# Splitting the mixer's first weight piece into the third buffer, merges first, and ring slots in order of use

### Which function is being tuned?

```python
n1 = _rmsnorm(h, g_mix[i])
z = n1 @ w_in[i]                                   # q,k,v | u,v | two branch gates
y_att = att.reshape(B, S, ATT_OUT_W) @ w_att_out[i]
y_gm = _spatial_gating(u_raw, v_raw, ...) @ w_gmlp_out[i]
gates = jax.nn.sigmoid(gate_logits.reshape(B, S, N_BRANCH, D))
merged = gates[:, :, 0] * y_att + gates[:, :, 1] * y_gm
h = h + merged @ w_out[i]
h = h + _moe(_rmsnorm(h, g_moe[i]), ...)           # top 4 of 32 experts, clamped SwiGLU
ple_gate = jax.nn.sigmoid(_rmsnorm(h, g_ple[i]) @ w_ple_gate[i])
h = h + ple_gate * (p[i] @ w_ple_proj[i])
return _rmsnorm(h, g_final)
```

### Which lines change?

The piece W_WO is split into the third buffer pair, right after W_GM + 1 and before W_GM + 2, the last piece of the gated MLP; both engines place it there, and `turn_of` swaps the two in the counts that TensorE waits on. W_WO + 3 follows it in the third pair, and W_WO + 1 and W_WO + 2 take the alternating pairs. VectorE has no split between W_GM + 2 and the merges any more; the low half of the merged rows of the first token block is made in two parts, with the last merge and the split of W_WO + 1 between them. The temporary `gated` of the merges moves from a ring slot to `stage`. TensorE's waits for the second half of the first block's split rows, ahead of `mixers_out(1, 0)`, go away (the wait for the counts of 4 stays, one step later). The tensors under the ring are laid out again, so that the slots are filled in the order 0 to 8, and each of the nine first chunks waits for the matching count.

```diff
--- before.py
+++ after.py
@@ -61,9 +61,11 @@
 TURN = 8
 
 RAW = 3
-SCRATCH = 6
-
-ORDER = [5, 6, 7, 3, 4, 8, 0, 1, 2]
+RAW_AT = (3, 4, 0)
+SCRATCH = 1
+THIRD = 8
+
+ORDER = [0, 1, 2, 3, 4, 5, 6, 7, 8]
 TURNS = ORDER[6:8] + ORDER[0:6]
 SPARE = ORDER[8]
 PIECE = 2048
@@ -94,23 +96,23 @@
         def split(name, shape):
             return until_moe.enter_context(nc.sbuf_tensor(name, shape, F32R))
 
+        def other(name, slots):
+            until_moe.enter_context(nc.sbuf_tensor(name, [P, slots, SLOT], F32))
+
+        other("load2", 1)
+        g_hi, g_lo = split("g_hi", [P, 6, T]), split("g_lo", [P, 6, T])
+        a_hi, a_lo = split("a_hi", [P, 2, T]), split("a_lo", [P, 2, T])
+        other("heads", 1)
+        other("loads01", 2)
         w_hi, w_lo = split("w_hi", [P, 2, PIECE]), split("w_lo", [P, 2, PIECE])
         x_hi, x_lo = split("x_hi", [P, 2 * D]), split("x_lo", [P, 2 * D])
-
-        until_moe.enter_context(nc.sbuf_tensor("loads", [P, RAW, SLOT], F32))
-        g_hi, g_lo = split("g_hi", [P, 6, T]), split("g_lo", [P, 6, T])
-        a_hi, a_lo = split("a_hi", [P, 2, T]), split("a_lo", [P, 2, T])
-        until_moe.enter_context(nc.sbuf_tensor("heads", [P, SLOT], F32))
         third_hi, third_lo = split("third_hi", [P, PIECE]), split("third_lo", [P, PIECE])
     with ExitStack() as after_moe:
         def ending(name, shape, dt=F32R):
             return after_moe.enter_context(nc.sbuf_tensor(name, shape, dt))
 
-        ending("spare_slots", [P, RAW, SLOT], F32)
-        pg_lo1 = ending("pg_lo1", [P, 2, PIECE])
+        pg_split = [(ending(f"pg_hi{k}", [P, 2, PIECE]), ending(f"pg_lo{k}", [P, 2, PIECE])) for k in range(2)]
         xq_hi, xq_lo = ending("xq_hi", [P, 2 * D]), ending("xq_lo", [P, 2 * D])
-        pg_split = [(ending("pg_hi0", [P, 2, PIECE]), ending("pg_lo0", [P, 2, PIECE])),
-                    (ending("pg_hi1", [P, 2, PIECE]), pg_lo1)]
     ring = sb("ring", [P, RING, SLOT])
     h = sb("h", [P, TB, D])
     xn = sb("xn", [P, TB, D])
@@ -144,9 +146,9 @@
     qkT = scratch[:, 3072:6144].rearrange("p (c t) -> p c t", c=12)
     vsb = scratch[:, 6144:7680].rearrange("p (b n) -> p b n", b=TB)
     prob = stage[:, 0:1536].rearrange("p (b g s) -> p b g s", b=2, g=GROUPS)
-    small = ring[:, SCRATCH + 2, :]
+    small = ring[:, THIRD, :]
     wsT = small[:, 0:1536].rearrange("p (g i) -> p g i", g=GMG)
-    gated = small[:, 1536:2048]
+    gated = stage[:, 0:BLKN]
     probT = small[:, 2048:3584].rearrange("p (q n) -> p q n", q=2)
     vals = small[0:SLOTS_PER_GROUP, 2816:2816 + GROUPS * SKEW].rearrange("p (g u) -> p g u", g=GROUPS)
     gain_moe = xt[:, 0:D]
@@ -228,9 +230,13 @@
 
     def split_of(p, w):
 
-        if p == W_WO + 2:
+        if p in (W_WO, W_WO + 3):
             return (third_hi if w is w_hi else third_lo)[:, :]
-        return w[:, (W_WO if p == W_WO + 3 else p) % 2, :]
+        return w[:, (p - 1 if p > W_WO else p) % 2, :]
+
+    def turn_of(p):
+
+        return {W_WO: W_WO - 1, W_WO - 1: W_WO}.get(p, p)
 
     def halves(p, w):
 
@@ -243,7 +249,7 @@
 
     def early_slot(k):
 
-        return ring[:, RAW + k % RAW, 0:words(k)]
+        return ring[:, RAW_AT[k % RAW], 0:words(k)]
 
 
     pieces = [(k, w) for k in range(n_early) for w in range(0, words(k), PIECE)]
@@ -365,15 +371,16 @@
         for k in range(2 * LOADS):
             s = ORDER[k % RING]
             if k < RING:
-                if s < RAW:
+                if s == 0:
+                    sp.wait_ge(lo_ready, W_WO + 1)
+                elif s < 3:
+                    sp.wait_ge(piece_done, W_WO)
+                elif s < 5:
+                    sp.wait_ge(lo_ready, W_WO + 2 * (s - 2))
+                elif s < 7:
+                    sp.wait_ge(piece_done, W_WO + 3)
+                else:
                     sp.wait_ge(piece_done, len(pieces))
-                elif s < SCRATCH:
-                    last = max(n for n in range(n_early) if n % RAW == s - RAW)
-                    sp.wait_ge(lo_ready, first_piece[last + 1])
-                elif s < SCRATCH + 2:
-                    sp.wait_ge(piece_done, W_WO)
-                else:
-                    sp.wait_ge(piece_done, W_WO + 3)
             else:
                 sp.wait_ge(moe_free, TURN + k + 1 - RING)
             moe_load(s, k % LOADS, k // LOADS)
@@ -481,10 +488,10 @@
                 eng.wait_ge(first_in, 16)
             elif w == 0 or p == 1:
                 eng.wait_ge(early_in[k % RAW], 16 * (k // RAW + 1))
-            if p == W_WO + 2:
-                eng.wait_ge(merged_ready, 4)
+            if p == W_WO:
+                eng.wait_ge(mixed_done, 1)
             elif p >= 2:
-                eng.wait_ge(piece_done, p - 2 if p == W_WO + 3 else p - 1)
+                eng.wait_ge(piece_done, p - 2 if p > W_WO else p - 1)
             raw, hi = halves(p, w_hi)
             eng.activation(hi, raw, ACT.Copy).then_inc(hi_ready, 1)
 
@@ -595,8 +602,9 @@
             eng.wait_ge(y_read, k + 1)
             evac(G_GB + k, sig[:, k, :], BLKN, ACT.Sigmoid)
         high(W_GM + 1)
+        high(W_WO)
         high(W_GM + 2)
-        high(W_WO)
+        high(W_WO + 1)
 
         for b in range(TB):
             eng.wait_ge(mT_done, b + 1)
@@ -604,7 +612,6 @@
                 eng.activation(xh_tb[:, b, 4 * k:4 * k + 4, :].rearrange("p c t -> p (c t)"), bank(2 * b + k),
                                ACT.Copy).then_inc(mT_hi, 1)
             if b == 0:
-                high(W_WO + 1)
                 high(W_WO + 2)
         high(W_WO + 3)
 
@@ -734,9 +741,9 @@
 
         def low(p):
 
-            eng.wait_ge(hi_ready, p + 1)
-            if p >= 2 and p != W_WO + 2:
-                eng.wait_ge(piece_done, p - 2 if p == W_WO + 3 else p - 1)
+            eng.wait_ge(hi_ready, turn_of(p) + 1)
+            if p >= 2 and p != W_WO:
+                eng.wait_ge(piece_done, p - 2 if p > W_WO else p - 1)
             (raw, lo), (_, hi) = halves(p, w_lo), halves(p, w_hi)
             eng.tensor_tensor(lo, raw, hi.bitcast(F32), ALU.subtract).then_inc(lo_ready, 1)
 
@@ -859,6 +866,7 @@
                               g_hi[:, 2 * k:2 * k + 2, :].rearrange("p c t -> p (c t)").bitcast(F32),
                               ALU.subtract).then_inc(gT_ready, 1)
         low(W_GM + 1)
+        low(W_WO)
         low(W_GM + 2)
 
         def merge(k):
@@ -871,20 +879,20 @@
             eng.tensor_tensor(m, m, gated, ALU.add).then_inc(merged_ready, 1)
             eng.wait_ge(merged_ready, k + 1)
 
-        def merged_low(b):
-            for k in range(2):
+        def merged_low(b, half=None):
+            for k in (range(2) if half is None else (half,)):
                 eng.wait_ge(mT_hi, 2 * b + k + 1)
                 eng.tensor_tensor(xl_tb[:, b, 4 * k:4 * k + 4, :].rearrange("p c t -> p (c t)"), bank(2 * b + k),
                                   xh_tb[:, b, 4 * k:4 * k + 4, :].rearrange("p c t -> p (c t)").bitcast(F32),
                                   ALU.subtract).then_inc(mT_ready, 1)
 
-        low(W_WO)
         merge(0)
         merge(1)
         merge(2)
-        merged_low(0)
+        merged_low(0, 0)
         merge(3)
         low(W_WO + 1)
+        merged_low(0, 1)
         merged_low(1)
         low(W_WO + 2)
         low(W_WO + 3)
@@ -1074,8 +1082,8 @@
 
         def weights(p, n):
 
-            eng.wait_ge(hi_ready, p + 1)
-            eng.wait_ge(lo_ready, p + 1)
+            eng.wait_ge(hi_ready, turn_of(p) + 1)
+            eng.wait_ge(lo_ready, turn_of(p) + 1)
             return [split_of(p, v).rearrange("p (c n) -> p c n", n=n) for v in (w_hi, w_lo)]
 
 
@@ -1269,8 +1277,6 @@
         eng.wait_ge(mT_ready, 1)
         mixers_out(0, 0)
         merged_transposed(1)
-        eng.wait_ge(mT_hi, 2)
-        eng.wait_ge(mT_ready, 2)
         mixers_out(1, 0)
         eng.wait_ge(y_read, 8)
         eng.wait_ge(mT_hi, 4)
```

### What did one profiled run look like?

One profiled execution on the slowest core, in us unless ns is written; L12 is line 12 of the kernel. 1 busy time (PEld: TensorE's weight loads), 2 busy tenths in 40 slices (PEclk: granted clock), 3 DMA queues, 4 the chain that ended last, 5 costly groups with the idle time before them and its releaser, 6 DMA issues.

```text
span 1197.1 us, 12214 instructions
## 1 busy us (share of the span) xinstructions
PE 1101.6 (92%) x5040; PEld 506.6 (42%) x5040; DVE 293.1 (24%) x392; ACT 235.2 (20%) x308; POOL 29.4 (2%) x36
## 2 busy tenths in 40 slices
PE   6999998999999999989898989898989898989887
PEld 5987887733333333323232323232323232323235
DVE  4456576412111111102020202020211111111125
ACT  4554733201011010102010201020102010102033
POOL 1400000000000000000000000000000000000001
PEclk9999999899999999999999999999999999999989
DMA  9852446989999999999999999999999999999970
GB/s 309 285 211 106 164 153 237 424 359 429 427 428 426 427 428 428 429 428 429 429 429 429 429 429 428 427 429 429 427 429 429 429 429 429 426 426 428 428 321 36
DMA packets 37369, 449.53 MB, mean 376 GB/s; under 512 B 4191, under 2 KB 7931, under 8 KB 10620
## 3 DMA queue, kind: packets, MB, share of 16 engines
q1 hardware_dynamic: 35824, 444.89, 88.9%
q10 hardware_dynamic: 956, 2.36, 0.7%
q0 software_dynamic: 560, 1.86, 0.4%
HBM read 448.03 MB, written 1.07 MB: 375 GB/s over the span
## 4 chain that ended last, share of the span: by engine, by line
PE 54%; DMA 35%; DVE 8%; issue 2%; ACT 1%; DVEq 0%; SPq 0%; POOLq 0%; POOL 0%; ACTq 0%
DMA ring<-in_w_moe 34%; PE ps L1374 29%; PE ps L1071 5%; PE ps L1072 5%; PE ps L1073 5%; DVE work L1014 2%; DVE work L1010 2%; DVE work L1009 1%; PE ps L1434 1%; PE ps L1403 1%; PE ps L1346 1%; DVE stage L1018 1%; DMA ring<-in_w_in 1%; PE ps L1145 1%; PE ps L1315 1%
## 5 line engine op out<-in xcount | busy, mean ns | idle before, releaser
L1374 PE MATMUL ps<-ring,xt 128*64 128x512 f32 x2048 | 452.8, 595 | 49.4 <-DMA ring<-in_w_moe 49.4
L1374 PEld LDWEIGHTS ps<-ring,xt 128*64 128x64 f32 x2048 | 141.6, 137 | 353.2 <-issue 261.3
L1374 PE MATMUL ps<-ring,stage 128*64 128x512 f32 x1024 | 224.8, 597 | 0.3 <-DMA ring<-in_w_moe 0.3
L1009 DVE TENSOR_SCALAR work<-ps 128x512 f32<-128x512 f32 x32 | 22.0, 688 | 461.1 <-PE ps L1374 461.1
L1374 PEld LDWEIGHTS ps<-ring,stage 128*64 128x64 f32 x1024 | 72.2, 138 | 146.1 <-issue 144.9
L655 ACT ACTIVATE work<-work 128x512 f32<-128x512 f32 x32 | 20.2, 630 | 566.1 <-DVE work L1009 566.1
L1023 DVE TENSOR_TENSOR h<-h,ps 128x1024 f32<-128x1024 f32 x32 | 39.1, 1221 | 313.4 <-PE ps L1434 312.9
L741 DVE TENSOR_TENSOR w_lo<-ring,w_hi 128x2048 fp32r<-128x2048 f32 x30 | 71.6, 2386 | 60.8 <-ACT w_hi L489 60.8
L1071 PE MATMUL ps<-w_hi,x_hi 128*128 128x512 f32 (+1 forms) x168 | 65.3, 389 | 1.1 <-DVE w_lo L741 0.9
L1073 PE MATMUL ps<-w_lo,x_hi 128*128 128x512 f32 (+1 forms) x168 | 63.8, 380 | 0.0
L1072 PE MATMUL ps<-w_hi,x_lo 128*128 128x512 f32 (+1 forms) x168 | 63.8, 380 | 0.0
(11 more groups left out here) (190 smaller groups left out, 804.0 us busy)
## 6 DMA issues: line engine op xcount, KB each, us to landing
ring<-in_w_moe SPq DMA_DIRECT2D x192, 2048.0 KB, 31.9
ring<-in_w_in SPq DMA_DIRECT2D x10, 2048.0 KB, 8.0
ring<-in_w_out SPq DMA_DIRECT2D x2, 2048.0 KB, 7.2
ring<-in_w_ple_gate SPq DMA_DIRECT2D x2, 2048.0 KB, 35.1
ring<-in_w_in SPq DMA_DIRECT2D x3, 1024.0 KB, 10.1
ring<-in_w_gmlp_out SPq DMA_DIRECT2D x1, 2048.0 KB, 8.1
ring<-by_dist SPq DMA_DIRECT2D x1, 1536.0 KB, 10.5
h<-in_x SPq DMA_DIRECT2D x2, 512.0 KB, 4.7
```

The lines of the kernel that those rows point to most:

```text
L1009: eng.tensor_scalar(glu[:, s, :], bank(s), LIMIT, None, ALU.min).then_inc(glu_ready, 1)
L1374: last = eng.matmul(o[r, :], x[:, r], w[:, e, cw, n0:n0 + BLKN], start=False, stop=stop, skip_group_check=True)
```

### How long did it take before?

| | |
|---|---|
| time, median of 3 runs | 1195.83 us (1194.88 to 1199.17) |
| the profiled execution: its time, its span | 1198.92 us, 1197.1 us |
| PE busy | 1101.6 us (92%) |
| DVE busy, ACT busy | 293.1 us (24%), 235.2 us (20%) |
| DMA mean over the span | 376 GB/s, 449.53 MB |
| DMA in the middle slices of the MoE | 426 to 429 GB/s |

### What was expected?

The prediction took the DMA rate of the MoE's weight stream and TensorE's path through the mixer to the experts' start as the bounds. It summed 1195.8 - 4.9 = 1190.9 us, range 1187.5 to 1195.0.

### What happened to the run time?

Run time stayed within half a per cent, down by 0.37%.

| | before | changed |
|---|---|---|
| time, median | 1196.51 us (1194.41 to 1199.64, 16 runs) | 1192.91 us (1189.56 to 1194.52, 16 runs) |
| ratio, with 95% interval | | 0.9963 (0.9952 to 0.9974) |
| profiled execution: its time, its span | 1198.92 us, 1197.1 us | 1194.29 us, 1192.5 us |
| PE busy | 1101.6 us (92%) | 1099.8 us (92%) |
| DMA mean over the span | 376 GB/s | 377 GB/s |

A forecast was written before the change was run, and what follows sets the result against it.

The forecast's parts named there:

- TensorE's path to the experts: Through the mixer: its length sets when the experts start and the weight stream runs steadily; 4.9 us shorter.
- the first fill of the nine slots: Ring refill ahead of the experts: starts about 4 us earlier, had some 3 us to spare, should not undo the gain.
- The way to the other side: Before the experts: first chunks or router and gain loads delay them over 5 us, about 1197 us; no separate chance given.
- The term of the sum: Mixer's second piece: starts at about 200.4 us, 4.9 us earlier, and everything to the first freed chunk shifts alike.
- 0.6 us of waits: TensorE between about 193.7 us and the mixer's second piece: about 0.6 us of waits left with merges first.
- 6.1 us of work: TensorE in the same stretch, at full clock: 16 transposes about 2.0 us, 18 matmuls about 4.1 us.
- the start from 1195.8 us: Whole kernel: the time before the change, from which the predicted gain of 4.9 us was subtracted.

The follow-up runs named there:

- the first four experiments: Relaid slots alone, ratio 1.0002; two merges moved ahead of the split, 0.9995; third buffer with split held, 1.0006; first fill held, 1.0046; ratios to the kernel before.

### Why was the prediction right, and where its terms were off?

**What makes the kernel faster.** The main cause is that VectorE's merges of the two branches no longer wait behind the split of the mixer's first weight piece. Counted from the high part that ScalarE makes as soon as the gated MLP's second-last piece is multiplied (the mark in what follows), TensorE reached the transposes of h after 27.58 us in the changed kernel, in both of its traces, and 32.21 us before: 4.63 us less, beside 4.4 us (3.1 to 5.7) in the times of the first comparison and 2.5 us (1.0 to 4.2) in a second set of runs. With that split held at its old place ahead of the merges, and its third buffer kept, the stretch was 31.76 us and the kernel took 1.0006 of the time of before (0.9991 to 1.0020). With the relaid slots alone it took 1.0002 (0.9989 to 1.0016). Without the early merges neither the buffer nor the layout gives a gain that shows in the time; in the stretch the buffer alone gives 0.45 us.

**What was predicted, step by step.** The prediction said that TensorE's path to the experts (the mixture of experts' matmuls) sets the end, because the DMA stream of their weights pauses with nine full slots until TensorE frees the first. That held: from the experts' start to the end took 953.4 to 953.9 us in seven traces, whatever came ahead of it. It said that the first fill of the nine slots had slack, some 3 us, and would start some 4 us earlier too. In kind that held, and the slack was larger: the pause was worth 5.0 us before and 3.7 us after, which with an experts' start 4.57 us earlier puts the fill's end some 3.3 us earlier. When the first fill was held for 12 to 13 us longer the last sum of the experts came only 9.15 us later (ratio to before 1.0046, 1.0029 to 1.0063). It also shows how near the limit is: an estimate from these numbers is that an experts' start more than 3.7 us earlier again would gain nothing beyond that, unless the fill starts earlier too.

**The way to the other side.** The prediction's strongest rival was that the first chunks, or the loads of the router's weights and the gain, delay the experts by more than 5 us, to about 1197 us. They did not: these two loads took 6.5 and 13.1 us from issue to landing, 6.4 and 13.1 before, and the experts start 4.57 us earlier in the one trace than in the other.

**The term of the sum that was a little off.** The prediction put the mixer's second piece 4.9 us earlier, leaving 0.6 us of waits. It was 4.51 us earlier from the mark (15.60 to 11.09 us), and 4.63 us by the transposes of h. From where TensorE first runs dry, 194.81 us, to the second piece at 201.87 us are 7.06 us, where 6.1 us of work and 0.6 us of waits had been put in. The waits were 0.67 us (0.41 ahead of the first transposes, 0.26 ahead of the mixer's first piece), close to what was put in. The work was 6.39 us: the first step of the mixer's first piece has 0.47 us on the chain instead of 0.23, and the rest is rounding. The gain was put that much too large. The time came out at 1192.91 us and not at 1190.9 us; the start from 1195.8 us, where the runs of before beside it gave 1196.51, is 0.7 us of the 2.0 between them, and the predicted gain of 4.9 us lies within the measured interval of 3.1 to 5.7 us.

**How the 4.6 us come about.** They are not two waits removed by two edits. Merges that start at once bring the first transposes from 7.17 to 4.44 us behind the mark, 2.73 us. The end of W_GM + 2, the gated MLP's last piece, comes from 11.13 to 6.96 us, 4.17 us: the other 1.4 us go with the clock. Before, TensorE idled for 3.2 us and was then granted 0.66 of its clock from 195 to 200 us, the lower of its levels (1.2 and 2.4 GHz) for a part of it, so that eight transposes took 1.94 us; in the changed kernel it idles for 0.66 us in the 10 us around it, is granted 1.00, and they take 1.14 us. The last 0.46 us is a second wait: before, TensorE idled for 0.88 us ahead of the mixer's second piece, until its low part was made; the changed kernel idles for 0.26 us ahead of the first piece and not ahead of the second. That wait of before was an effect of the late merges too: the high part of the piece waited for W_GM + 2, and that for the merges. With the third buffer kept and the split held at its old place the high part waited for neither, and its low part still began 12.71 us behind the mark (13.16 before), because VectorE makes it behind the last merge, which waited for TensorE's late steps. The Trainium skill, page "TensorE: Matmul & The Clock Gate", section "What's actually happening", says that the throttled state is the default and that activity releases it; the traces agree, as in this part of the kernel each of the three with that gap has the fall (0.66, 0.67, and 0.80 with 0.86 in windows of 5 us; before, relaid slots alone, split held) and the five traces without it have none.

**What the third buffer adds.** Moving two merges ahead of the split, with the old buffers, shortened the stretch by 2.63 us (29.58, and 29.59 again). The chain of waits gives the remaining 2.0 us to VectorE: between its first merge and the mixer's second piece it had two splits of 2.29 us to make, and with the third buffer it has one, as the other is made 7.6 us ahead of the merges in idle time. The two kernels also differ in when VectorE makes the low half of the merged rows, in one wait of TensorE's and in the layout; of these only the layout was run alone. The Trainium skill, page "VectorE: DVE Perf Modes", section "The TRN2 errata — SBUF-src ops pay a fixed extra latency per instruction", states 2291 ns for a float32 tensor_tensor that adds 2048 elements; the trace has 2.28 or 2.29 us for each of these splits, which subtract, so that an engine that is made to wait for one has a known price.

**What is not settled.** The mixer's stretch, exact to 0.01 us between executions, does not show as exactly in the times. With two merges moved the times gave 0.6 us (a gain of 2.0 to a loss of 0.7) on one chip and 2.5 us (1.0 to 4.1) on another, against 2.6 us in the stretch; the changed kernel gave 4.4 and 2.5 us in its two sets against 4.6. What scatters is seen: from h's transposes to the experts 18.9 to 21.8 us, along with the granted clock in that stretch, and 188.2 to 192.0 us ahead of the mark. Whether an earlier mixer also shifts the mean of that scatter, one trace of each kernel and set of runs cannot say. In the second set the two kernels have the same ratio, 0.9979, with medians of 1194.38 and 1193.27 us. Both sets weighted by their intervals give 0.9969 for the changed kernel and 0.9988 for the two merges alone, 2.3 us apart, but with an uncertainty of about 1.5 us: that the third buffer's 2.0 us arrive in the time in full is likely, not shown.

### What carries over to other kernels?

Where an engine of the side chain (here VectorE) has both preparation for a later step and the work that the matmul engine waits for next, do the preparation ahead of it in idle time or behind it, and look for the buffer that forces it in between. Judge a gap on the matmul engine by its length and by the clock that follows it: behind a gap of 3.2 us, 1.4 us more were lost. And where a full prefetch ring makes the stream pause, measure that pause: it is about what an earlier start can still win, here some 3 to 3.7 us.

### What did the runs show that was not expected?

Executions of one kernel differ by up to 6 us, and the mean granted clock goes along with it: in the 29 runs of the kernel before beside the first four experiments, those at a clock of 0.990 to 0.993 took 1194.9 to 1198.2 us and those at 0.987 to 0.989 took 1196.1 to 1201.0 us. The traces place a part of it behind the mixer, where TensorE waits for the router's small steps on VectorE and the two groups of gathers of the first experts' rows take between 5.24 us (3.24 + 2.00) and 7.36 us (3.57 + 3.79), by the level of the clock. These falls of the clock come without a long gap: in all eight traces the longest idle time that TensorE's timeline shows between h's transposes and the fall is 0.72 us, and in the trace of the kernel before the clock granted was then 0.50 from 231 to 241 us. What brings them on was not tested.
